# Order of weight chunks and splits around the stage transitions of a two-block transformer kernel

### What is the reference?

```python
# block 1, per layer l
h = rmsnorm(x, attn_norm[l])
...
x = x + mixed @ w_out[l]
x = x + conv_ffn(rmsnorm(x, ffn_norm[l]), w_up[l], conv_w[l], conv_b[l], w_down[l])
# block 2, per layer i
mod_x = (jax.nn.silu(c) @ w_mod[i] + b_mod[i])[:, None, :]
sh1, sc1, ga1, sh2, sc2, ga2 = jnp.split(mod_x, 6, axis=-1)
hx = rmsnorm_2(x, g_pre_mix[i]) * (1.0 + sc1) + sh1
...
x = x + ga1 * rmsnorm_2(mix_x, g_post_mix[i])
fx = rmsnorm_2(x, g_pre_ffn[i]) * (1.0 + sc2) + sh2
yx = conv_ffn_2(fx, w_up[i], w_ffn_conv[i], b_ffn_conv[i], w_down[i])
x = x + ga2 * rmsnorm_2(yx, g_post_ffn[i])

def conv_ffn_2(h, w_up, w_c, b_c, w_down):
    u = dwconv3(h @ w_up, w_c, b_c)      # three taps along the tokens
    gate, val = jnp.split(u, 2, axis=-1)
    return (jax.nn.silu(gate) * val) @ w_down
```

### What does the change do?

Three things are moved in the chunk order: in block 2's two four-tile transitions the first weight chunk of the next stage comes between the chunks of the two modulation rows. The unread products of these transitions are left out, and those of the last two-tile transition become (2, 1). The first weight part of the next stage is split ahead of the last half's statistics on ScalarE, and in a two-tile transition behind the last normalisation on VectorE. The first gated product is split by ScalarE and VectorE instead of GpSimd, the banks of the down projection are opened as its first steps come, and the third weight part of the down projection is copied ahead of the last silu. In block 1's attention, the last weight splits follow the output splits on VectorE.

```diff
-        def add_ffn(wu, wd, ph):
+        def add_ffn(wu, wd, ph, between=None):
             for j in range(NJ):
                 add_tiles(kt_cols(wu, j * P, P), kt_cols(wu, DFF + j * P, P))
+                if between and j == 0:
+                    between()
...
             for m in HY[0::2]:
+                if l and m == HY[2]:
+                    add_mod(1, MOD2[l - 1]["end"][1:], False)
...
-            add_mod(1, MOD2[l]["ffn"])
-            add_ffn(A["w_up_2"][l], A["w_down_2"][l], ph)
-            add_mod(1, MOD2[l]["end"])
+            add_mod(1, MOD2[l]["ffn"][:1])
+            add_ffn(A["w_up_2"][l], A["w_down_2"][l], ph, lambda: add_mod(1, MOD2[l]["ffn"][1:], False))
+            add_mod(1, MOD2[l]["end"][:1])
...
# TensorE, down projection
-                banks = [(t, h, "VS"[t % 2], open_("VS"[t % 2], ph, "down", t, h)) for t in tiles for h in range(2)]
-                for (t, h, kind, b), j, w in piece_order(banks, NJ, True, True):
+                opened = {}
+                for (t, h), j, w in piece_order([(t, h) for t in tiles for h in range(2)], NJ, True, True):
+                    kind = "VS"[t % 2]
+                    if j == 0:
+                        opened[t, h] = open_(kind, ph, "down", t, h)
+                    b = opened[t, h]
...
-                        pe.wait_ge(act_split, at("act_split", ph, j))
+                        pe.wait_ge(act_split if j else first_split, at("act_split" if j else "first_split", ph, j))
...
# TensorE, transitions
-                to_features2(ph + ("mix",), ..., (0, 6, 0, 2) if l else (0, 4))
+                to_features2(ph + ("mix",), ..., () if l else (0, 4))
...
-                to_features2(ph + ("ffn",), range(nt), MOD2[l]["ffn"], (0, 5) if last else (0, 6, 0, 2))
+                to_features2(ph + ("ffn",), range(nt), MOD2[l]["ffn"], (2, 1) if last else ())
...
# GpSimd, split(j): product 0 is no longer split here
-                if j == 0:
+                if j == 1:
                     gp.wait_ge(V_full, at("V_full", ph, "up", NJ - 1, 1))
...
             for j in range(NJ):
-                split(j)
+                if j:
+                    split(j)
...
# VectorE, transition
                 normalise2(nph, nt - 2, xn4[:, nt - 2, :])
-                splits_to(first, 0)
+                if nt == 4:
+                    splits_to(first, 0)
                 normalise2(nph, nt - 1, xn4[:, nt - 1, :])
+                if nt == 2:
+                    splits_to(first, 0)
...
# VectorE, attention of pair p
-                    if p in early[1]:
+                    if p < n and p in early[1]:
                         splits_to(early[0], p - early[1][0])
...
                         split_out(u["dst"], b[:, 0:SEQ if u["nseg"] == 2 else P], "V_free", ph, "pv", 2 * p - 3)
+                    if p >= n and p in early[1]:
+                        splits_to(early[0], p - early[1][0])
...
+            def first_low(ph, ntok, act):
+                v.wait_ge(first_high, at("first_high", ph, 0))
+                v.tensor_tensor(hL[:, 0, 0:ntok], act[:, 0, 0:ntok], hH[:, 0, 0:ntok].bitcast(F32), ALU.subtract).then_inc(first_split, told("first_split", ph, 0))
...
# ScalarE, transition
                 for t in range(nt):
                     for h in range(1 if what == "out" else 0, 2):
+                        if (t, h) == (nt - 1, 1):
+                            splits_to(first, 0)
                         post_half(ph, what, stage_, t, h)
...
-                if nt == 2:
-                    norm(0)
-                    splits_to(first, 0)
-                    norm(1)
-                else:
-                    norm(2)
-                    row(0)
-                    splits_to(first, 0)
-                    norm(3)
-                    row(1)
+                norm(nt - 2)
+                row(0)
+                norm(nt - 1)
+                row(1)
...
# ScalarE, feed-forward
+                    if j == NJ:
+                        splits_to(first_piece[ph, "down"] + 2, 0)
...
                             ac.wait_ge(V_full, at("V_full", ph, "up", j, g))
+                            if (j, g) == (NJ - 1, 1):
+                                ac.wait_ge(ffn_act, at("ffn_act", ph, 0))
+                                copy(hH[:, 0, 0:ntok], (act1 if ph[0] == "b1" else act2)[:, 0, 0:ntok]).then_inc(first_high, mark("first_high", ph, 0))
...
# ScalarE, behind the attention of block 1
+                splits_to(first_piece[ph, "out", 0], 1)
                 load_table(ACT.Sqrt)
```

More of the change, by code:

```diff
@@ L209, in build @@
         act_split = sem("act_split")
+        first_high = sem("first_high")
+        first_split = sem("first_split")
         feat_high = sem("feat_high")
@@ L269, in build @@
         first_gain_in = sem("first_gain_in")
-        SEM = {"act_split": act_split, "feat_high": feat_high, "gain_rows_in": gain_rows_in, "gains_in": gains_in, "piece_high": piece_high,
+        SEM = {"act_split": act_split, "first_split": first_split, "feat_high": feat_high, "gain_rows_in": gain_rows_in, "gains_in": gains_in, "piece_high": piece_high,
                "piece_split": piece_split, "V_full": V_full, "V_free": V_free, "S_full": S_full, "S_free": S_free, "block2_in":
@@ L339, in build, with add_raw @@
         section = [0]
-        def add_raw(w, c0, n):
+        def add_raw(w, c0, n, apart=True):
             kin = w.shape[0] // P
@@ L349, in add_raw @@
             freed.append(("pe", raws[0]))
-            if pieces and pieces[-1][2] == section[0]:
+            if apart and pieces and pieces[-1][2] == section[0]:
                 section[0] += 1
@@ L406, in build, with add_mod @@
         HY = (2, 3, 4, 5, 0, 1)
-        def add_mod(l, cs):
+        def add_mod(l, cs, apart=True):
             for c in cs:
                 for h in range(2):
-                    add_raw(A["w_mod_2"][l, h * D // 2:(h + 1) * D // 2, :], 512 * c, 512)
+                    add_raw(A["w_mod_2"][l, h * D // 2:(h + 1) * D // 2, :], 512 * c, 512, apart)
         for l in range(L):
@@ L935, in _ @@
                 pe.wait_ge(pick_made, 2)
-                to_features2(ph + ("mix",), range(4 if l else NT), MOD2[l - 1]["end"] if l else MOD2[l]["start"], (0, 6, 0, 2) if l else (0, 4))
+                to_features2(ph + ("mix",), range(4 if l else NT), MOD2[l - 1]["end"] if l else MOD2[l]["start"], () if l else (0, 4))
                 def hyena_columns(s):
@@ L1513, in ffn_taps @@
                         splits_to(first_piece[ph, "up"] + 2 * j + g)
+                        if (j, g) == (NJ - 1, 1):
+                            first_low(ph, ntok, act2)
                         v.wait_ge(V_full, at("V_full", ph, "up", j, g))
@@ L1541, in ffn_taps_joint @@
                     u = cbuf(n)[:, SEQ:2 * SEQ]
+                    if n == 2 * NJ - 1:
+                        first_low(ph, SEQ, act1 if ph[0] == "b1" else act2)
                     v.wait_ge(low_half, at("low_half", ph, j, g))
```

### What did one profiled run look like?

One profiled execution on the slowest core, in us unless ns is written; L12 is line 12 of the kernel. 1 busy time (PEld: TensorE's weight loads), 2 busy tenths in 40 slices (PEclk: granted clock), 3 DMA queues, 4 the chain that ended last, 5 costly groups with the idle time before them and its releaser, 6 DMA issues.

```text
span 1716.2 us, 22859 instructions
## 1 busy us (share of the span) xinstructions
PE 1642.1 (96%) x8638; PEld 1314.7 (77%) x8638; DVE 1108.8 (65%) x1816; ACT 833.4 (49%) x1520; POOL 265.6 (15%) x329
## 2 busy tenths in 40 slices
PE   8998999999999999999899999999999998999998
PEld 7767888787677887778657688888788695678876
DVE  5685899456868997564574554444433676579964
ACT  5555666455556665331354433333311543557753
POOL 2000111800002115300000001111452000001162
PEclk9999999999999999999999999999999998999999
DMA  8455766555569555532274533333232443146652
GB/s 269 161 185 170 213 193 186 183 193 169 185 210 269 162 162 179 180 129 81 73 271 137 159 99 98 99 98 99 84 118 98 143 130 98 50 129 188 186 175 96
DMA packets 267343, 262.02 MB, mean 153 GB/s; under 512 B 8965, under 2 KB 208937, under 8 KB 266594
## 3 DMA queue, kind: packets, MB, share of 16 engines
q1 hardware_dynamic: 262994, 246.15, 47.1%
q0 software_dynamic: 3952, 14.08, 2.4%
q10 hardware_dynamic: 288, 0.33, 0.1%
HBM read 259.39 MB, written 1.13 MB: 152 GB/s over the span
## 4 chain that ended last, share of the span: by engine, by line
PE 81%; DVE 10%; ACT 4%; DMA 2%; issue 2%; SPq 1%; DVEq 0%; ACTq 0%
PE psv L564 60%; PE pss L564 18%; DVE wL L1252 2%; PE pss L614 2%; DMA ring<-in_w_up 1%; ACT scr L2049 1%; DVE scr L1441 1%; SPq L1030 1%; ACT wH L1898 1%; PE psv L614 1%; DVE scr L1440 1%; SPq L1049 1%; ACT scr L1898 1%; DVE W L1673 0%; ACT L2007 0%
## 5 line engine op out<-in xcount | busy, mean ns | idle before, releaser
L564 PE MATMUL psv<-hHL,wH 128*128 128x512 f32 (+1 forms) x1952 | 639.5, 390 | 3.3 <-DVE wL L1252 3.3
L1252 DVE TENSOR_TENSOR wL<-ring,wH 128x1024 fp32r<-128x1024 f32 (+2 forms) x364 | 452.7, 1248 | 260.6 <-ACT wH L1898 257.5
L1898 ACT ACTIVATE wH<-ring 128x1024 fp32r<-128x1024 f32 (+2 forms) x364 | 376.4, 1040 | 301.8 <-PE psv L564 285.1
L564 PE MATMUL psv<-hHL,wL 128*128 128x256 f32 (+1 forms) x1504 | 465.2, 309 | 0.0
L564 PEld LDWEIGHTS psv<-hHL,wH 128*128 128x128 f32 x1952 | 363.4, 188 | 87.0 <-DVE wL L1252 6.8
L564 PE MATMUL psv<-wH,hHL 128*128 128x512 f32 (+2 forms) x936 | 321.5, 393 | 22.6 <-DVE wL L1252 7.5
L564 PEld LDWEIGHTS psv<-hHL,wL 128*128 128x128 f32 x1504 | 283.6, 189 | 15.8
L564 PE MATMUL pss<-wH,hHL 128*128 128x512 f32 (+3 forms) x808 | 273.0, 383 | 0.0
L564 PEld LDWEIGHTS psv<-wH,hHL 128*128 128x128 f32 x936 | 177.5, 191 | 65.9 <-DVE wL L1252 13.5
L564 PE MATMUL psv<-wL,hHL 128*128 128x512 f32 (+2 forms) x468 | 181.5, 388 | 0.0
L564 PEld LDWEIGHTS pss<-wH,hHL 128*128 128x128 f32 x808 | 151.8, 189 | 29.2
(11 more groups left out here) (264 smaller groups left out, 1695.2 us busy)
## 6 DMA issues: line engine op xcount, KB each, us to landing
ring<-in_w_up SPq DMA_DIRECT2D x176, 512.0 KB, 5.2
ring<-in_w_mod SPq DMA_DIRECT2D x96, 512.0 KB, 4.8
ring<-in_w_down SPq DMA_DIRECT2D x88, 512.0 KB, 4.4
ring<-in_w_in SPq DMA_DIRECT2D x52, 512.0 KB, 4.6
ring<-in_w_out SPq DMA_DIRECT2D x32, 512.0 KB, 4.7
ring<-in_w_in SPq DMA_DIRECT2D x8, 384.0 KB, 5.7
W<-gate_scratch POOLq DMA_DIRECT2D x3, 1024.0 KB, 4.9
ring<-in_w_in SPq DMA_DIRECT2D x8, 288.0 KB, 6.5
```

The source lines that it names most:

```text
L564: return pe.matmul(o, a, b, start=start, stop=stop, skip_group_check=True)
L1252: v.tensor_tensor(lo, raw, hi.bitcast(F32), ALU.subtract).then_inc(piece_split, told("piece_split", p))
L1898: return ac.activation(o, i, ACT.Copy)
```

### How long did it take before?

| | |
|---|---|
| median of three runs | 1715.91 us (1715.8 to 1717.53) |
| profiled execution | 1718.0 us, span 1716.2 us |
| granted TensorE clock, mean | 0.981 |
| PE busy | 1642.1 us (96%) |
| DVE busy | 1108.8 us (65%) |
| ACT busy | 833.4 us (49%) |
| POOL busy | 265.6 us (15%) |
| chain that ended last | PE 81%, DVE 10%, ACT 4%, DMA 2%, issue 2% |

### What was predicted before the run?

TensorE, busy 96% of the span, was taken as the bound. Savings of 16.3 us, plus 2 us for fewer half-speed stretches, less 1 us for extra ScalarE and VectorE work, gave 17 us: 1699 us, range 1692 to 1707.

### Faster or slower?

Change in run time: -0.23%.

Over 20 runs each, the kernel takes 1714.31 us (1708.01 to 1717.65) with the change and 1716.25 us (1712.8 to 1723.97) without it: the medians are 1.9 us apart, and the ratio over all runs is 0.9977 (0.9966 to 0.9988), 2 to 6 us faster. The forecast was 1699 us, with 1692 to 1707 as the range.

What follows compares the result with a forecast made beforehand.

Steps and rivals of the forecast that it cites:

- each four-tile transition would save 1.3 us: Two four-tile transitions: unread products of 4.66 and 1.1 us go, a stop of about 4.5 us comes; 2.6 us together.
- The way to a slower kernel that the forecast named: Stop inside both modulation rows halves speed through the transposes; each transition loses 5 us, ending at 1720 us; slower 0.02.
- The waits at the start of the down projections: Down projections: shorter waits for the first product's split and VectorE's last tap; 3.4 us saved.
- The waits for the third weight part: Three two-tile down projections: waits of 1.4 us each, behind a table load, go; 4.2 us saved.
- The waits behind the attention's last output split: Attention of block 1: output split no longer behind a weight split; 2.9 of 6.6 us saved.
- The last two-tile transition: Five unread products of 3.97 us and a 1.2 us weight split ahead of the second tile's normalisation; 3.2 us saved.
- The 2 us credited for shorter half-speed stretches: Whole kernel: shorter stops avoid some half-speed stretches that follow a long one; 2 us saved.

### Why was the prediction wrong?

The main cause. The change placed the next stage's first weight chunk between the modulation chunks, so in each four-tile transition the fourth modulation chunk could load only when the first had been used, and TensorE stopped 4.6 us for it in the middle of the second modulation row. The granted clock then fell to 0.50, and the products that turn rows into columns, the transposes and the first products of the next stage behind it, 19.4 us without a gap plus 4.3 us, ran at 1.2 GHz. The two transitions together grew from 53.8 to 65.8 us. The changed kernel took 1714.3 us against 1716.3 for the kernel before. Beside a kernel before at 1718.0 us, it took 1697.8 us with the old chunk order put back there, and with it ScalarE's split of the first weight part at its old place. With the late chunk kept and the stop filled with ten unread products it took 1696.0 us, and the two transitions 46.7 us. The chunk came as late as ever, so it was the half speed behind the stop that made the transitions longer.

Point by point:

- The forecast that each four-tile transition would save 1.3 us is the step that failed; each lost 6.0 us on average. The 1.3 us were 5.8 us of unread products less a stop of 4.5 us; the old stop of 2.4 us, which went as well, was not credited. The stop itself measured 4.6 us. What was left out of the sum is its effect on the clock. With the clock held, the two transitions took 7.1 us less than before the change (46.7 against 53.8). In the kernel before, the unread products between the second and third tile had ended a half-speed stretch (4.66 us of them, and behind them four transposes took 0.60 us, where the changed kernel's took about 1.1 us). The forecast counted them as pure waste and credited their time, while the same change brought the longer stop ahead of all four tiles.
- The way to a slower kernel that the forecast named was this mechanism, at 5 us a transition, with a chance of 0.02 for a slower kernel. The transitions lost 6.0 us each; that later weight loads would eat the rest did not come, and the other gains kept the kernel from getting slower. That the clock would fall could be read before: the kernel's own stop of 2.45 us was followed by column products of 1.87 us where the ones ahead of it took 1.05 us. A stop nearly twice as long, ahead of the same work, deserved to be the likeliest case.
- The other waits went as forecast, in kind and roughly in size. The waits at the start of the down projections fell from 8.3 to 4.7 us (3.4 us forecast, in which three cuts from 1.6 to 1.0 us were entered as 0.5 each; 3.6 measured, the three waits now 1.06 us). The waits for the third weight part fell from about 4.3 us in all to 0.6 us (4.2 forecast, 3.7 measured). The waits behind the attention's last output split fell from 6.6 to 2.7 us (2.9 forecast, 3.9 measured). The last two-tile transition, from its first unread product to the first up product, fell from 15.6 us (1506.13 to 1521.69) to 10.9 us (1511.12 to 1522.01): 4.7 us where 3.2 were forecast. Part of that was not in the forecast's reason for it: the two unread products between the tiles fill a stop of 0.91 us, and the second tile's transposes and small products take 1.9 us at full clock instead of 3.5 at half.
- The 2 us credited for shorter half-speed stretches came out the other way over the kernel: the mean granted clock fell from 0.981 to 0.975 in the profiled executions.
- Together the other parts hold: with the chunk order and the unread products of the four-tile transitions put back, and ScalarE's split there, the kernel took 0.9908 of the time before (0.9886 to 0.9931), about 16 us less, beside the 14 to 15 us that the forecast had for all but these transitions.
- One small loss was not foreseen. At the end of block 1 the changed kernel's VectorE reached the first context tile's normalisation earlier, waited 4.4 us for rows loaded by GpSimd's queue, and TensorE stopped 3.06 us where it had stopped 0.71 us; a half-speed stretch followed. Between the third step of that down projection and the first context transposes the changed kernel's lead over the kernel before fell from 10.4 us (660.77 against 671.17) to 6.3 us (690.49 against 696.83), so this gave back about 4 us. The four kernels with parts put back or the stop filled show the same wait (4.5 to 5.0 us), so it stands in their times too; its cause was not tried by itself.

The changed kernel's rows for that last point, of VectorE and of PE:

```profile
680.15 1.29 DVE L1322 SCALAR_TENSOR_TENSOR scr<-xs,rr,W 128x1024 f32<-128x1024 f32 x1 [4.41 <-DMA W<-mix_scratch]
...
683.16 0.50 PE L570 MATMUL psv<-wH,hHL 128*128 128x512 f32 x1 [3.06 <-DVE wL L1263]
...
685.13 0.63 PE L570 MATMUL pss<-wL,hHL 128*128 128x512 f32 x1
```

A product that takes 0.39 us where the granted clock is 1.00 takes 0.63 us there.

### What carries over to other kernels?

Price a stop of TensorE with the work that stands behind it: ahead of transposes and small products, 4.6 us of waiting cost about 9.5 us through the clock here, since the stretches became 19.1 us shorter for two stops that were merely filled. Before unread products are taken out, look at the granted clock on both sides of them; and if a late load cannot be helped, work issued inside the wait can keep the clock: ten unread products of 4.58 us in a stop of 4.6 us delayed the late chunk's products by at most 0.3 us. When a load is moved forward in a ring of slots, ask which load moves back, and what use must now come before it.

### What did the runs show of the hardware?

- A TensorE that shows no gap does not have to return to full clock. In the 19.4 us from 968.3 on it ran columns and transposes back to back at 0.50; it rose only about 4 us into the dense products of the up projection. In the second four-tile transition the window 1358.4 to 1377.8 shows the same 0.50. With six unread products among the same transposes (4.50 us of them), the clock was back at 1.00 behind them.
- The Trainium skill, in "TensorE: Matmul & The Clock Gate", section "What's actually happening", says that half rate is the default state and that activity releases it. The fall behind the stop and the rise in the dense products agree with that; that 19.4 us of transposes and small products without a gap did not release it is what the window rows show, and they decide.
- The step down does not come with each stop: waits of 1.06 us ahead of the down projections are followed by products of 0.39 us, those of 4.6 us, and those of 2.0 to 2.5 us in the transitions, by half speed, at once or within the next 2 us or so. In the last two-tile transition of the kernel before, waits of 1.37 and 0.91 us with transposes of 0.66 us between them were followed by the same fall: the clock was 0.98 over the first tile and 0.50 over the second.
- The same kernel's runs differ by up to 10 us (1708.0 to 1717.7 us), and the times go with the mean granted clock: 0.977 or 0.978 in the runs below 1711 us, 0.971 or 0.972 in the two above 1717 us.
